# Five output projections and their norms with tokens on partitions

## What was changed

The five output projections multiply with the activations stationary (128 tokens) and the weights moving (512 output features), so that a result has tokens on partitions: per chunk, two token blocks times four rows of tiles times three products of 512 columns. The weights of these stages are laid out by rows on the host. The residual is held as two blocks of 128 tokens by 2048 features; VectorE adds into it straight from PSUM and takes the statistics with bn_stats and bn_aggr; gains and offsets are loaded as rows broadcast over the partitions. TensorE turns the normalised rows back, 32 transposes of 128 x 128 for each of the four norms, in five groups placed between the first products of the next stage. The first product of a next stage waits for a pair of tiles instead of a quarter. The last norm, too, is taken with tokens on partitions, and the output is stored in eight pieces. GpSimd has no part in these norms any more. The old norm helpers are removed.

```diff
+GROUPS = [(0, 2), (2, 2), (4, 4), (8, 4), (12, 4)]
+NGROUP, NPAIR = len(GROUPS), MT // 2
+TURN_BEFORE = {1: 1, 3: 2, 6: 3, 10: 4}
...
+BY_TOKEN = ("mix0_out", "down0", "attn_out", "down1", "last_out")
+BLOCK0 = {n: 4 * i for i, n in enumerate(BY_TOKEN)}
+FEEDS = {"mix0_out": ("up0", 0), "down0": ("attn_in", 1), "attn_out": ("up1", 2), "down1": ("rnn_in", 3)}
+FED_BY = {nxt: (name, occ) for name, (nxt, occ) in FEEDS.items()}
...
+        def multiply_by_token(pe, name, moving, ready=None, cuts=(), banks_read=None):
+
+            per, nch = 2, NCHUNK_OF[name]
+            for i in spans(pe, name, cuts):
+                for t in range(per):
+                    pe.wait_ge(acc_free, TASK0[name] + i * per + t + 1)
+                    if banks_read:
+                        banks_read(i, t)
+                    for c in range(nch):
+                        at_c = t * nch + c
+                        s = at_c % 2
+                        if t == 0 and ready:
+                            ready(pe, c)
+                        pe.wait_ge(weights_split, CHUNK0[name] + i * (per * nch) + at_c + 1)
+                        if c < nch - 1:
+                            places = [(b, kk) for kk in range(CK) for b in range(2)]
+                        else:
+                            places = [(b, kk) for b in range(2) for kk in range(CK)]
+                        for b, kk in places:
+                            bank, k = 4 * t + b, CK * c + kk
+                            w_hi, w_lo = (w[:, s, kk * CF * P:(kk + 1) * CF * P] for w in (whi, wlo))
+                            x_hi_b, x_lo_b = (moving(k, at0 + b * P, at0 + (b + 1) * P) for at0 in (0, T))
+                            nc.tensor.matmul(acc[:, bank, :], x_hi_b, w_hi, start=(k == 0), stop=False)
+                            nc.tensor.matmul(acc[:, bank, :], x_hi_b, w_lo, start=False, stop=False)
+                            last = nc.tensor.matmul(acc[:, bank, :], x_lo_b, w_hi, start=False,
+                                                    stop=(k == CK * nch - 1))
+                            if k == CK * nch - 1 and b == 0:
+                                last.then_inc(block_done, 1)
+                        last.then_inc(chunk_used, 1)
+
...
-        def dve_residual():
-            def after(i, t, task, n):
-                nc.vector.wait_ge(chunk_used, n + 1)
-                for f in range(CF):
-                    o = read_out(etmp[:, f, :], 4 * t + f)
-                o.then_inc(acc_free, 1)
-                if (i, t) == (1, 1):
-                    dve_add(3)
-            return after
-
-        def dve_add(m):
-
-            zt = z[:, 4 * m:4 * m + 4, :]
-            nc.vector.drain()
-            nc.vector.scalar_tensor_tensor(zt, zt, ALPHA, etmp[:], ALU.mult, ALU.add).then_inc(z_ready, 1)
-
-        def dve_between(i, t, c):
-            if c == 1 and i + t:
-                dve_add(2 * i + t - 1)
-
...
-        def pe_norm_sums(pe, occ, src):
-
-            pe.wait_ge(partials, occ + 2 if occ < 4 else occ + 1)
-            pe.matmul(acc[:, 1, 0:T], ones[:], zsum[:, T:2 * T], start=True, stop=False)
-            if src is not None:
-                pe.matmul(acc[:, 0, 0:T], ones[:], zsum[:, 0:T], start=True, stop=False)
-            keep_clock(pe, 10)
-            if src is not None:
-                pe.wait_ge(z_ready, 4 * occ + 4)
-                for m in range(12, 16):
-                    o = pe.matmul(acc[:, 0, 0:T], ones[:], src[:, m, :], start=False, stop=(m == 15))
-                o.then_inc(mean_sums, 1)
-            pe.wait_ge(sq_ready, 4 * occ + 4)
-            for f in range(4):
-                o = pe.matmul(acc[:, 1, 0:T], ones[:], esq[:, f, :], start=False, stop=(f == 3))
-            o.then_inc(sums_ready, 1)
-            if occ < 3:
-                keep_clock(pe, 32)
-
...
+        def wait_block(eng, name, q, b, n):
+
+            if b == 0:
+                eng.wait_ge(block_done, BLOCK0[name] + q + 1)
+            else:
+                eng.wait_ge(chunk_used, n + 1)
+
+        def part(b, at0, n):
+            return z[:, b, at0:at0 + n]
+
+        def affine(dve, b, at0, n):
+
+            zp = part(b, at0, n)
+            dve.scalar_tensor_tensor(zp, zp, moments[:, b, 0:1], row_g[:, at0:at0 + n], ALU.subtract, ALU.mult)
+            dve.drain()
+            return dve.scalar_tensor_tensor(zp, zp, rst[:, b:b + 1], row_b[:, at0:at0 + n], ALU.mult, ALU.add)
+
+        def group_cols(g):
+            return GROUPS[g][0] * P, GROUPS[g][1] * P
+
+        def group_affine(dve, nxt, g, b):
+
+            at0, n = group_cols(g)
+            if nxt == "rnn_in":
+                o = dve.scalar_tensor_tensor(u_tok[:, b, at0:at0 + n], part(b, at0, n), rst[:, b:b + 1],
+                                             pre_row[:, at0:at0 + n], ALU.mult, ALU.mult)
+            elif g < 2:
+                o = affine(dve, b, at0, n)
+            else:
+                zp = part(b, at0, n)
+                dve.wait_ge(tok_norm, 6 * FED_BY[nxt][1] + 2 * (g - 2) + b + 1)
+                dve.tensor_tensor(zp, zp, row_g[:, at0:at0 + n], ALU.mult)
+                dve.drain()
+                o = dve.tensor_tensor(zp, zp, row_b[:, at0:at0 + n], ALU.add)
+            if b:
+                o.then_inc(x_tok, 1)
+
+        def group_norm(act, occ, g, b):
+
+            zp = part(b, *group_cols(g))
+            act.wait_ge(ln_shift, 2 * occ + b + 1)
+            act.activation(zp, zp, ACT.Identity, bias=shift[:, b:b + 1], scale=rst[:, b:b + 1]).then_inc(tok_norm, 1)
+
+        def dve_rstd(dve, count, b, n=1):
+            dve.wait_ge(ln_std, count)
+            dve.reciprocal(rst[:, b:b + n], std[:, b:b + n])
+            dve.drain()
+
+        def dve_shift(dve, b):
+            dve.scalar_tensor_tensor(shift[:, b:b + 1], moments[:, b, 0:1], -1.0, rst[:, b:b + 1],
+                                     ALU.mult, ALU.mult).then_inc(ln_shift, 1)
+
+        def dve_residual(name):
+            occ = FEEDS[name][1]
+
+            def after(i, t, task, n):
+                dve, q = nc.vector, 2 * i + t
+                if name == "mix0_out" and q == 0:
+                    dve.wait_ge(z_landed, 16)
+                for b in range(2):
+                    zp = part(b, 512 * q, 512)
+                    wait_block(dve, name, q, b, n)
+                    o = dve.scalar_tensor_tensor(zp, zp, ALPHA, acc[:, 4 * t + b, :], ALU.mult, ALU.add)
+                    if b:
+                        o.then_inc(acc_free, 1)
+                    dve.drain()
+                    dve.bn_stats(stats[:, b, q, :], zp)
+                    if q == 3:
+                        dve.drain()
+                        dve.bn_aggr(moments[:, b, :], stats[:, b].rearrange("p q s -> p (q s)")).then_inc(ln_var, 1)
+                        if b == 0:
+                            dve.wait_ge(rows_landed, 16 * (2 * occ + 2))
+                        dve_rstd(dve, 2 * occ + b + 1, b)
+                        if name == "down1":
+                            dve_pre_affine(dve, b)
+                        else:
+                            dve_shift(dve, b)
+                            group_affine(dve, FEEDS[name][0], 0, b)
+            return after
+
...
+        def dve_pre_affine(dve, b):
+            for q in range(4):
+                affine(dve, b, 512 * q, 512).then_inc(z_norm, 1)
+
+        def pair_ps(j):
+            return acc[:, 4 + j % 4, :].rearrange("p (k n) -> p k n", k=2)
+
+        def pair_lo(dve, nxt, j):
+            dve.wait_ge(x_hi, READY0[nxt] + j + 1)
+            dst = xhl[:, 2 * j:2 * j + 2, :]
+            dve.tensor_tensor(dst[:, :, T:2 * T], pair_ps(j), dst[:, :, 0:T].bitcast(F32), ALU.subtract)               .then_inc(moving_ready, 1)
+
+        def pair_hi(act, nxt, j):
+            act.wait_ge(turned, NPAIR * FED_BY[nxt][1] + j + 1)
+            act.activation(xhl[:, 2 * j:2 * j + 2, 0:T], pair_ps(j), ACT.Copy).then_inc(x_hi, 1)
+
+        def group_turn(pe, nxt, g):
+            src = u_tok if nxt == "rnn_in" else z
+            k0, n = GROUPS[g]
+            pe.wait_ge(x_tok, NGROUP * FED_BY[nxt][1] + g + 1)
+            for k in range(k0, k0 + n):
+                for b in range(2):
+                    o = pe.transpose(acc[:, 4 + k // 2 % 4, (k % 2) * T + b * P:(k % 2) * T + (b + 1) * P],
+                                     src[:, b, k * P:(k + 1) * P], ident[:])
+                if k % 2:
+                    o.then_inc(turned, 1)
+
+        def turn_before(pe, nxt):
+            def before_k(k):
+                if k in TURN_BEFORE:
+                    group_turn(pe, nxt, TURN_BEFORE[k])
+                if k % 2 == 0:
+                    pe.wait_ge(moving_ready, READY0[nxt] + k // 2 + 1)
+            return before_k
+
+        def norm_pe(pe, nxt):
+            keep_clock(pe, 24)
+            group_turn(pe, nxt, 0)
+
+        def norm_dve(dve, name):
+
+            nxt = FEEDS[name][0]
+            if name == "down1":
+                dve.wait_ge(pre_landed, 16)
```

(247 more changed lines are left out.)

224 lines of the change are left out of this document (52 added, 172 removed).

## The computation

```python
def first_block(x, ...):
    for layer in range(DEPTH):                      # 2
        mix = even_mixer(...) if layer % 2 == 0 else odd_mixer(...)   # ends in "... @ w_out"
        x = layer_norm(ALPHA * x + mix, ln1_g[layer], ln1_b[layer])
        x = layer_norm(ALPHA * x + conv_ffn(x, ...), ln2_g[layer], ln2_b[layer])  # ends in "... @ w_down"
    return x

def second_block(x, ln_pre_g, w_in, ..., w_o, ln_post_g):
    h = rms_norm_2(x, ln_pre_g)
    proj = h @ w_in
    ...
    y = merged @ w_o
    return x + rms_norm_2(y, ln_post_g)
```

## Baseline

| | before |
|---|---|
| median of 3 runs | 3606.42 us |
| lowest and highest | 3606.31, 3611.41 us |
| profiled execution, its own time | 3607.19 us |
| its span | 3605.3 us |
| PE busy, share of the span | 3450.6 us, 96% |
| DVE busy | 2311.8 us, 64% |
| ACT busy | 1428.3 us, 40% |
| POOL busy | 405.9 us, 11% |
| granted clock, mean of the span | 0.985 |
| GpSimd partial sums, L345, 60 of them | 73.0 us busy |
| transposes of 128 x 128 (L761), 32 of them | 4.1 us busy |
| one VectorE pass over 128 x 1024 (L450) | 1.23 us |
| last read-out begins (L283) | 3580.99 us from the start |
| last addition begins, takes (L1599) | 3599.68 us, 1.23 us |

### Its profile

The page is one execution under the profiler, slowest core; times in us unless marked ns, Lnnn a source line. Parts: engine busy times, 40 slices in busy tenths (PEclk is TensorE's granted clock), DMA queues, the critical chain, the costliest instruction groups (busy, mean ns, idle before and its releaser), DMA issues.

```text
span 3605.3 us, 48876 instructions
## 1 busy us (share of the span) xinstructions
PE 3450.6 (96%) x19568; PEld 2980.7 (83%) x19568; DVE 2311.8 (64%) x2199; ACT 1428.3 (40%) x1113; POOL 405.9 (11%) x240
## 2 busy tenths in 40 slices
PE   8999899999999999899999999989999899999997
PEld 7888788888888888688888888878788788788886
DVE  5754667788874466467888874458766556545666
ACT  5542344333333345444333333345533333343332
POOL 0400130111111101030111111100000000000002
PEclk9999899999999999999999999999999999999999
DMA  5444144554555544144555455534444434435543
GB/s 209 172 175 145 71 161 175 186 184 179 184 186 187 186 146 172 59 164 168 182 185 186 179 183 192 187 131 155 162 177 181 145 140 175 152 134 185 183 179 135
DMA packets 84065, 598.16 MB, mean 166 GB/s; under 512 B 9329, under 2 KB 10481, under 8 KB 12146
## 3 DMA queue, kind: packets, MB, share of 16 engines
q1 hardware_dynamic: 81216, 589.34, 45.3%
q10 hardware_dynamic: 2738, 7.23, 0.6%
HBM read 594.43 MB, written 2.10 MB: 165 GB/s over the span
## 4 chain that ended last, share of the span: by engine, by line
PE 66%; issue 19%; DVE 7%; ACT 3%; POOLq 2%; POOL 1%; DVEq 1%; DMA 0%; ACTq 0%
PE acc L263 38%; PE acc L262 20%; DVE w_lo L192 4%; PE acc L259 3%; ACT w_hi L188 2%; POOLq L346 2%; PE acc L260 1%; PE acc L1431 1%; POOL over L344 1%; PE acc L1482 0%; DVE u_tiles L283 0%; PE acc L360 0%; PE acc L386 0%; DVE over L283 0%; POOLq L730 0%
## 5 line engine op out<-in xcount | busy, mean ns | idle before, releaser
L263 PE MATMUL acc<-x_hi_lo,w_hi 128*128 128x512 f32 x6720 | 2367.9, 396 | 0.0
L192 DVE TENSOR_TENSOR w_lo<-w_raw,w_hi 128x2048 fp32r<-128x2048 f32 x560 | 1387.6, 2478 | 1096.5 <-ACT w_hi L188 1095.1
L262 PE MATMUL acc<-x_hi_lo,w_lo 128*128 128x256 f32 x6720 | 1894.8, 282 | 15.5 <-DVE w_lo L192 15.5
L188 ACT ACTIVATE w_hi<-w_raw 128x2048 fp32r<-128x2048 f32 x560 | 1073.0, 1916 | 1963.2 <-PE acc L263 1963.2
L263 PEld LDWEIGHTS acc<-x_hi_lo,w_hi 128*128 128x128 f32 x6720 | 1266.1, 188 | 297.6 <-issue 4.1
L262 PEld LDWEIGHTS acc<-x_hi_lo,w_lo 128*128 128x128 f32 x6720 | 1273.0, 189 | 31.1 <-DVE w_lo L192 12.2
L263 PE MATMUL acc<-hidden_hi_lo,w_hi 128*128 128x512 f32 x1728 | 604.4, 395 | 0.0
L262 PE MATMUL acc<-hidden_hi_lo,w_lo 128*128 128x256 f32 x1728 | 482.2, 279 | 3.5 <-DVE w_lo L192 3.5
L263 PEld LDWEIGHTS acc<-hidden_hi_lo,w_hi 128*128 128x128 f32 x1728 | 324.2, 188 | 76.3
L262 PEld LDWEIGHTS acc<-hidden_hi_lo,w_lo 128*128 128x128 f32 x1728 | 325.3, 188 | 5.2 <-DVE w_lo L192 4.4
L259 PE MATMUL acc<-x_hi_lo,w_hi 128*128 128x512 f32 x448 | 169.1, 410 | 48.0 <-DVE w_lo L192 32.7
(11 more groups left out here) (250 smaller groups left out, 1685.7 us busy)
## 6 DMA issues: line engine op xcount, KB each, us to landing
w_raw<-weights_dram SPq DMA_DIRECT2D x560, 1024.0 KB, 4.8
resid<-x_dram ACTq DMA_DIRECT2D x4, 512.0 KB, 10.3
over<-w_gates_dram ACTq DMA_DIRECT2D x1, 2048.0 KB, 7.4
out_dram<-resid SPq DMA_DIRECT2D x4, 512.0 KB, 2.7
over<-con_dram ACTq DMA_DIRECT2D x5, 128.0 KB, 2.4
par<-par_dram ACTq DMA_DIRECT2D x1, 525.0 KB, 12.2
over<-con_dram ACTq DMA_DIRECT2D x2, 256.0 KB, 7.3
over<-gmlp_ws_dram ACTq DMA_DIRECT2D x1, 512.0 KB
```

The source lines that it names most:

```text
L188: nc.scalar.activation(whi[:, slot, :], raw[:, slot, :], ACT.Copy).then_inc(weights_hi, 1)
L192: nc.vector.tensor_tensor(wlo[:, slot, :], raw[:, slot, :], whi[:, slot, :].bitcast(F32), ALU.subtract).then_inc(weights_split, 1)
L262: nc.tensor.matmul(*rest, start=False, stop=False)
L263: last = nc.tensor.matmul(*both, start=False, stop=(k == CK * nch - 1))
```

## Timing with the edit

New time over old: 0.9851, so faster.

After the change the kernel takes 3553.22 us (median of 4 runs, 3549.75 to 3561.96) against 3607.89 us before (4 runs): a ratio of 0.9851, 95% interval 0.9829 to 0.9872, or 54.7 us less. The prediction was 3560 us with a range of 3545 to 3580.

What follows compares the result with a forecast made beforehand. TensorE, busy for 96% of the span, was taken to bound the kernel. Gains of 16 + 19 + 14 = 49 us, less some 3 us for TensorE's clock, gave 3560 us, range 3545 to 3580.

Steps and rivals of the forecast that it cites:

- the three ordinary hand-overs: After mix0_out, down0 and attn_out: 17.6 us until the next stage's first product become 12.3, gaining 5.3 us three times: 16 us.
- the end: From the last read-out: 24.3 us become about 6 us of vector work plus 4.4 us of store, gaining 14 us.
- the hand-over after down1: After down1: 39 us become about 16 us of affine passes and squares plus 4 us of transposes, gaining 19 us.
- the 3 us that were allowed for the clock: Some 3 us taken off the gain for TensorE's clock after the idle stretch behind down1.
- the chunks: Five output projections: 136 weight chunks gain nothing, as 24 products of 512 columns take 5.5 us, like 16 pairs before.
- The strongest way to slower: Products with activations stationary step by 0.26 us instead of 0.23; 3,264 give back 98 us, ending at 3655 us; slower 0.04.

## Looking back

### Why the prediction was right

The forecast was 46 us less, the measurement 54.7 us less, inside the range. Of its terms the sum of the three ordinary hand-overs held and so did the end; the hand-over after down1 brought 10.8 us instead of 19, or 16 with the 3 us that were allowed for the clock behind it; and the chunks, put at nothing, gave 17.6 us. In the profiled executions, which differ by 45.1 us, another 15.1 us were lost at places that the forecast left out. These misses have opposite signs, so part of the closeness is luck.

**The main cause.** The time came from the hand-overs between stages and from the end. TensorE is the bottleneck, and it waited at each hand-over for a norm whose sums ran over partitions. With the new norms alone, and the old products put back, the kernel took 3569.0 us against 3608.7, a ratio of 0.9883 (0.9866 to 0.9900): 39.7 us. The new form of the products alone gave 3595.2 us, ratio 0.9953 (0.9934 to 0.9972): 13.5 us. Together that is 53.2 of the 54.7 us. How much of the 39.7 us comes from the statistics along the free axis, how much from starting the next stage on a pair of tiles instead of a quarter, and how much from the output in eight pieces, no run separates.

**What a chunk costs: the step that failed.** The prediction said that time goes by columns, that 24 products of 512 columns cost what 16 pairs of 512 and 256 columns do, and that nothing comes from the 136 chunks. In fact the five projections went from 772.9 to 755.3 us, 17.6 us less, and with the new form alone they took 752.5 us, 20.3 us less. The starts of two products, read to 0.01 us, were too coarse: 0.23 and 0.11 us stood for sums of columns and a fixed part. Cutting each long product into two of 256 columns raised a chunk from 5.44 to 5.76 us with the columns unchanged, so each product costs 0.0133 us on top. 24 instead of 32 products per chunk save 8 x 0.0133 x 136 = 14.5 us. The rest of the 17.6 to 20.3 us isn't explained: with that fixed cost a pair should take 0.347 us, as it did in down0 (0.346), but in mix0_out it took 0.353, while three long products took 0.680 us in both. Why a pair was slower in some stages stays open. The Trainium skill, in "TensorE: Matmul & The Clock Gate", section "Wait — 56ns, not 53.3ns?", names a fixed cost per matmul at full clock of about 2.5 ns. The kind of cost is the one seen here; its size isn't: this kernel's products, in fp32r and each with its own weight load, show 13 ns (0.2268 us less 512 columns at 2.4 GHz), and the measurement decides.

**Hand-overs after mix0_out, down0 and attn_out: right sum, wrong mechanism.** Forecast 16 us for the three; the traces show 28.1 us less in gaps and 11.9 us more in the first tasks behind them, net 16.2 us less. (A gap is the time without products between two stages, a first task the time of a stage's first 128 products with the transposes between them.) The prediction let the 24 clock-keeping products, 5.5 us, set the first transposes, with VectorE done after 3 us. VectorE in fact is done 5.8 us after the last product, because it splits a weight chunk first and comes to the second token block over 2 us late. With 8 such products instead of 24 the gaps stayed at 8.05 to 8.5 us. That two chains of nearly equal length stood side by side made the number right: that is luck. (The prediction's terms add up to 12.2 us, not 12.3; nothing hangs on it.) The 28 other transposes and late data cost 4.2 us in up0 and 4.6 us in up1, where 4.7 us had been allowed.

**Hand-over after down1: mis-sized.** Forecast 19 us, less 3 us for the clock; the gap fell from 39.0 to 20.9 us, but the first task of rnn_in grew from 22.7 to 30.0 us: 10.8 us in all. The gap had been put at 16 us. Each affine piece is two dependent passes of 0.75 us, so the eight pieces take 12 us, and the statistics of the second block stand between them. And rnn_in starts while TensorE, after idling for 12.9 us, is at the half clock: its first products step by 0.64 us per pair instead of 0.35. Such a stretch of 5.5 us costs 2.7 us, which is the size of the 3 us allowed. With 76 clock-keeping products there instead of 24, the first task took 27.1 us and the total 3551.2 us; but with 24 of them, the new norms and the old product form the first task took 27.1 us as well, so no gain from the longer row is shown.

**The end: right.** Forecast 14 us; from the last product to the end it was 24.3 us and is 8.7, so 15.6 us less. Squares, scaling and final pieces take 6.2 us, as forecast (6); behind them 2.5 us are left for the store, where 4.4 had been allowed.

**The strongest way to slower didn't come.** It needed 0.26 us per product with activations stationary. They step by 0.227 us. (Its 3655 us leaves out the 3 us for the clock; with them it is 3658.)

**The clock, and what else was lost.** The profiled execution after lost 15.1 us against before outside these places, and there TensorE was at the half clock for some 24 us more. The four runs after, at mean clocks of 0.983 to 0.987, took 3562 to 3550 us: this is scatter of the same size as the terms that were disputed. Not all of the 15.1 us need be scatter. In the gap before the stage gates and the task behind it, all four traces with the new norms are 3.5 to 4.0 us longer than before, with TensorE at the half clock as that stage starts, while the two traces with the old norms and the new product form, whole or cut in two, are 2.2 and 2.6 us shorter than before. No run tests why.

### What to carry to other kernels

Where a matrix product is followed by a norm over its features, put the tokens on partitions, so that the statistics lie along the free axis and the next stage waits for short vector work only; turn the result back between products that run anyway. Count the products as well as their columns, and read their cost over many of them, not from two starts. Before naming the chain that sets a gap, follow the vector engine's queue back past the last product: what it still has in front decides.

### What the runs showed of the hardware

- A product of 512 columns with its weight load steps by 0.2268 us, one of 256 columns by 0.1200 us in a run of its kind: each costs 0.0133 us besides its columns at 2.4 GHz.
- With 24 useless products (5.5 us) in a gap of about 8 us, the clock over the first 4 us behind it was 1.00 at five places and 0.57 at four; with 8 of them and 4.12 us of idling it was 0.50 at three places of three.
- Total times of one kernel spread over as much as 12 and 17 us (3549.75 to 3561.96 after, 3542.65 to 3559.97 with 76 products behind down1); after, in step with the mean granted clock, 0.987 to 0.983.
